# Down weights of the experts issued from ScalarE's DMA queue instead of SyncE's

**Profiler page.** One profiled execution on the slowest core, in us unless ns is written; L12 is line 12 of the kernel. 1 busy time (PEld: TensorE's weight loads), 2 busy tenths in 40 slices (PEclk: granted clock), 3 DMA queues, 4 the chain that ended last, 5 costly groups with the idle time before them and its releaser, 6 DMA issues. The chain is left out here.

```text
span 1051.9 us, 14867 instructions
## 1 busy us (share of the span) xinstructions
PE 907.5 (86%) x5957; PEld 581.6 (55%) x5957; DVE 429.8 (41%) x906; ACT 303.1 (29%) x542; POOL 198.6 (19%) x214
## 2 busy tenths in 40 slices
PE   6999998878699999989979999999659999777750
PEld 4775886555566666534669999744533444322220
DVE  4728996656428595312035422111341111111106
ACT  5435332455536776621300000011201111100002
POOL 0333330321012334423510000000111111011010
PEclk9999999899989999999989999999759999999995
DMA  9220221223267997999956550195359999999946
GB/s 327 94 92 1 94 71 43 61 61 117 85 221 261 341 372 306 356 411 354 395 185 177 184 185 21 26 341 205 109 206 395 414 413 413 414 413 414 404 167 238
DMA packets 87844, 246.87 MB, mean 235 GB/s; under 512 B 13088, under 2 KB 40928, under 8 KB 75360
## 3 DMA queue, kind: packets, MB, share of 16 engines
q1 hardware_dynamic: 66448, 144.45, 37.0%
q0 software_dynamic: 20560, 99.24, 25.0%
q10 hardware_dynamic: 768, 2.23, 0.6%
HBM read 238.50 MB, written 15.77 MB: 242 GB/s over the span
## 5 line engine op out<-in xcount | busy, mean ns | idle before, releaser
L1337 PEld LDWEIGHTS bank<-consts,ring 128*128 128x128 f32 x704 | 78.1, 143 | 38.6 <-ACT kT_s L1580 36.3
L1580 ACT COPY kT_s<-bank 128x1024 f32<-128x1024 f32 (+1 forms) x90 | 85.5, 996 | 45.7 <-PE bank L1337 45.7
L2357 PE MATMUL bank<-early,obT 128*64 128x512 f32 x352 | 82.0, 614 | 14.6 <-DMA early<-in_w_e_up 13.3
L1337 PE MATMUL bank<-consts,ring 128*128 128x128 f32 x704 | 89.5, 281 | 2.4 <-PEq L238 1.9
L2565 DVE TENSOR_TENSOR uT<-uT,bank 128x256 f32<-128x256 f32 x16 | 6.7, 421 | 182.2 <-ACT uT L2414 182.2
L491 POOL TENSOR_TENSOR w_lo<-w_raw,w_hi 128x512 fp32r<-128x512 f32 x37 | 49.1, 1329 | 105.0 <-ACT w_hi L534 105.0
L878 PE MATMUL bank<-w_hi,hT_hi_p 128*128 128x512 f32 x160 | 65.4, 408 | 0.0
L2357 PEld LDWEIGHTS bank<-early,obT 128*64 128x64 f32 x352 | 27.7, 141 | 66.8 <-issue 53.3
L878 PE MATMUL bank<-w_lo,hT_hi_p 128*128 128x512 f32 x160 | 62.5, 391 | 0.0
L878 PE MATMUL bank<-w_hi,hT_lo_p 128*128 128x512 f32 x160 | 62.4, 390 | 0.0
L2010 PE MATMUL bank<-w_o,uT 128*128 128x512 f32 x128 | 55.6, 593 | 2.6 <-PEq L251 2.6
(11 more groups left out here) (384 smaller groups left out, 1693.8 us busy)
## 6 DMA issues: line engine op xcount, KB each, us to landing
early<-in_w_e_gate SPq DMA_DIRECT2D x44, 512.0 KB, 13.8
early<-in_w_e_up SPq DMA_DIRECT2D x44, 512.0 KB, 16.5
early<-in_w_e_down SPq DMA_DIRECT2D x12, 1024.0 KB, 13.7
w_raw<-in_w_in SPq DMA_DIRECT2D x10, 1024.0 KB, 7.4
early_gates<-in_w_e_down SPq DMA_DIRECT2D x10, 1024.0 KB, 19.0
w_o<-in_w_e_gate SPq DMA_DIRECT2D x20, 512.0 KB, 13.5
w_o<-in_w_e_up SPq DMA_DIRECT2D x20, 512.0 KB, 15.8
uT<-in_w_e_down SPq DMA_DIRECT2D x10, 1024.0 KB, 14.5
```

Of the source, the lines that this page charges most:

```text
L1337: last = nc.tensor.transpose(bank[:, u, e * P:(e + 1) * P], ring[:, slot, at:at + P], ident)
L1580: nc.scalar.copy(kT[:, n % 2, u, :], bank[:, u, :]).then_inc(kT_kept, 1)
L2357: last = nc.tensor.matmul(bank[half(u), 2, :].rearrange("r (c n) -> r c n", c=2), xT[:, slot % 2, k, half(u)], gate_up_at(s, slot)[:, u, : ...
```

**Old kernel.**

| | us |
|---|---|
| median of 3 runs | 1060.15 (1057.28 to 1061.99) |
| profiled execution, its own time | 1053.66 |
| profiled execution, span | 1051.9 |
| TensorE busy | 907.5 (86%) |
| ScalarE busy | 303.1 (29%) |
| down product of pair 0 begins | 792.00 |
| down product of pair 15 begins | 1014.17 |

**Task.**

```
def run(args):
    t, e = args
    xb = x_pad[t]
    hdn = jax.nn.silu(xb @ w_gate[e]) * (xb @ w_up[e])
    return hdn @ w_down[e]

yb = lax.map(run, (slot_t.reshape(n_blk, MOE_BLK), blk_e))
y = jax.ops.segment_sum(yb.reshape(P, D) * slot_w[:, None], slot_t, num_segments=N + 1)[:N]
```

**Change tried.** SyncE no longer issues the down weights of pairs 3 and up. ScalarE issues them in its own DMA queue: those of pair p+3 right behind its copy of the output of pair p. In the loop ScalarE reads the two expert numbers into registers itself and issues the down weights before its sigmoid; it doesn't wait for the gate and up weights to land. What is loaded, and into which buffer, stays as it was, and so does everything else.

```diff
@@ block.sync
                 for q in range(2):
                     sp.wait_ge(gu_done, 2 * (p - NGU) + q + 1)
                     load_gate_up(sp, s, a, p, q)
-                sp.wait_ge(y_done, p - NWD + 1)
-                load_down(sp, s, a, p)
             sp.wait_ge(turns_ready, 1)
             turns = sp.value_load(nturn[0:1, 0:1], min_val=1, max_val=1 + MAXOB // 2)
             with sp.Fori(0, turns) as i:
...
                 sp.wait_ge(gu_free, i + 1)
                 for q in range(2):
                     load_gate_up(sp, s, a, LAST, q, e)
-                sp.wait_ge(y_done, LAST - NWD + 1)
-                sp.wait_ge(down_free, i + 1)
-                sp.wait_ge(s.gate_up_in[LAST % NGU][0], i * 64 + 64 * (LAST // NGU + 1))
-                load_down(sp, s, a, LAST, e)
...
@@ block.scalar
                 keep(p, y_done, p + 1)
+
+                if NGU <= p + NWD < LAST:
+                    load_down(act, s, a, p + NWD)
             act.wait_ge(turns_ready, 1)
             turns = act.value_load(nturn[0:1, 0:1], min_val=1, max_val=1 + MAXOB // 2)
             with act.Fori(0, turns) as i:
+                e = [act.value_load(be[0:1, bass.ds(2 * i + u, 1)], min_val=0, max_val=NE - 1) for u in range(2)]
+                act.wait_ge(y_done, LAST - NWD + 1)
+                act.wait_ge(down_free, i + 1)
+                load_down(act, s, a, LAST, e)
                 act.wait_ge(gu_free, i + 2)
                 sigmoid()
```

**Predicted.** The prediction took the expert stage to be bounded by DMA traffic from about 790 us. The last down weights landing 4.8 us later, with all behind them moved along, gave 1060.15 + 4.8 = 1065 us, range 1058 to 1070.

**Outcome.** The edit cost 0.72% of the run time.

The kernel with the change took 1065.22 us (median; 1062.96 to 1072.76), where the kernel before took 1057.28 us in the same series of runs; the ratio is 1.0072, 95% interval 1.005 to 1.0095. That is 7.6 us more (5.3 to 10.0). The profiled execution has a span of 1061.2 us against 1051.9. These 9.3 us are more than the medians differ, since the profiled execution of the kernel before was a quick one: 1053.66 us, under all nine of this series (lowest 1055.46).

The account below looks back on a forecast made before the run.

Parts of the forecast that it names:

- order: Late in the expert stage, pair 14's down weights go ahead of its gate and up weights, which come 5.1 us later.
- tail: Last pair's down weights issue at about 1011.6, behind pair 14's copy and register loads, landing at 1018.7: 4.8 us later.
- the full stretch: Expert stage from about 790 us, bounded by DMA traffic at 414 GB/s; same bytes moved, so it can't get shorter.
- The other side: Near the stage's end, queues fill idle slots at 1000 to 1003, pair 14 undelayed: 5 us sooner, 1054.5; faster 0.09.

**Why the prediction was right, and where its sizes were off.**

The forecast was 1065 us, 4.8 us slower than before, in the range of 1058 to 1070; measured were 1065.22 us and 7.6 us more than the kernel before beside it (5.3 to 10.0). Slower by more than half a per cent, which is what came (0.72%), had been given a chance of 0.46, hardly more than the 0.45 for less than that. That the median was met to 0.2 us is luck: the forecast started from 1060.15 us for the kernel before, which took 1057.28 in this series, and its loss was 2.8 us too small; the two cancel. The direction and the two causes, order and tail, were right. In the traces the last down product began 5.7 us late where 4.8 were forecast, and it took 1.6 us longer, which the forecast didn't have.

**The main cause.** The stage is bound by the bytes of weights, and the change moves the same bytes. What it changes is who lands first. About half of the loss is order: down weights, which nobody needs yet, pass gate and up weights for which TensorE waits (9.9 us late at pair 13, 3.6 at the end). The other half is the tail: the last pair's down weights are issued only behind the output copy of the pair before, when the DMA engines have run empty, so that TensorE waits 2.1 us for them, and the last product runs at a lower clock (1.6 us), for which no run shows the reason. With only the last load put back on SyncE the kernel was 0.35% slower than before (0.07 to 0.62), and with only that load moved to ScalarE also 0.35% (0.19 to 0.51). Together that is 0.70%, and the whole change cost 0.72%; the intervals are wide, so the halves are rough.

**The bandwidth.** The forecast said that the change can't shorten the full stretch. Right: 413 GB/s from 950 to 980 us against 414 before. The Trainium skill says in "DMA: Bandwidth & Descriptors", section "Issuing engines are not separate DMA queues", that loads from several engines run on the same 16 DMA engines and interleave, and that only issue time is saved. The trace agrees by these two rates.

**The order.** The forecast let one pair of down weights, 5.1 us, go ahead of pair 14's gate and up. The mechanism was right; the place and the size were not. Two pairs go ahead of pair 13's, as they had of pair 7's (a wait of 6.87 us at 890.12), and pair 14 waits for nothing. The second half of pair 13's gate and up, counted from the first down product, and the last down product:

| kernel | pairs of down weights moved ahead of pair 13's | second half of pair 13 | last down product |
|---|---|---|---|
| before | 0 | 183.68 | 222.17 |
| only the last load on ScalarE | 0 | 183.23 | 223.47 |
| all but the last on ScalarE | 2 | 193.15 | 225.35 |
| the change | 2 | 193.59 | 227.85 |
| all early, the last too | 3 | 199.71 | 234.14 |

A pair of down weights is 2.1 MB, 5.1 us at 414 GB/s; two make 10.1 (9.5 and 9.9 measured) and three 15.2 (16.0 measured, in the slowest execution of that kernel). In the trace of the change the last piece of the up weights of pair 13 was issued at 959.19 us and took 28.15 us, while pair 14's down weights were issued 8.3 us later on ScalarE (967.48) and landed after 8.5 and 12.7 us, so they overtook them. The Trainium skill says in "DMA: Bandwidth & Descriptors", section "Queues, rings and completion order", that each DMA engine goes round robin between the queues for which it has work; what the trace shows of the overtaking agrees.

Most of the 10 us is won back: TensorE needs 32.2 us from the second half of pair 13 to the last down product when it waits for nothing (1022.77 - 990.57, with the last load back on SyncE), where it took 38.5 us in the kernel before, waiting for most of the loads. So 9.9 us of delay leave 3.6 at the end (193.59 + 32.20 - 222.17). The forecast had the copy of pair 14's output end 5.1 us later than before, at 1008.1 us. It ended at 1011.3, which on the count from the first down product is 6.5 us later.

**The tail.** The forecast gave 3.5 us to the register loads, from SyncE's chain before the change (981.4 to 984.9). That was misread: 984.89 is the fourth weight load behind them, and the first was issued at 983.44, after 2.0 us:

```profile
983.44 0.36 SPq L2140 DMA_DIRECT2D early<-in_w_e_gate  x1
```

On ScalarE the issue came 1.3 us after the copy's end, at 1012.66. The forecast gave 7.1 us from issue to landing, 5.1 of transfer and 2 around it, which stood in no row; it took 8.7. The two errors nearly cancel: from the copy's end to the last down product it was 10.3 us, where 10.6 were forecast. TensorE had the last hidden rows transposed from 1018.47 on and would have begun the down product 1.1 us later, at 1019.6, as at pair 14 (1005.45 to 1006.56); it began at 1021.64, a wait of 2.1 us. The product took 5.25 us and not 3.65, with a granted clock of 0.58 from 1021 to 1024 us; these 1.6 us the forecast put at nothing. The sum: 3.6 + 2.1 + 1.6 = 7.3 of the 7.6 us.

**The other side.** The forecast's way to a faster kernel was that the two queues fill the idle DMA slots near the end while pair 14 isn't delayed. They were not filled: the share was 0.03 from 1009 to 1012 us, since the last load stood behind a copy. The price of 5 us was too high as well: a share of 0.28 over the 3 us from 1000 to 1003 leaves 2.2 us idle. Issuing that load early, behind the copy of pair 12, did away with TensorE's wait for it, and the kernel was still 0.83% slower than before (0.48 to 1.17), with pair 13 held up by three pairs of down weights. That also refutes the theory that the late last load alone is at fault.

**Still open.** Whether ScalarE's queue costs something by itself, apart from order, was not isolated. The rates speak against it (413 GB/s with it, 414 without), and so does the table, where the delay goes with the number of pairs moved ahead. Two attempts to keep the queue and restore the order missed it: issued behind the sigmoid of the pair before, the first loads came too late to fill the DMA engines (385 GB/s early in the stage) and the rest still overtook, 1.2% slower; issued behind the copy of the pair before, the down weights were late themselves, with waits of 4 to 6 us for them, 1.3% slower. Issuing the down weights one pair closer from the middle on left the kernel 0.45% slower (0.22 to 0.68), against 0.35% with only the last load put back on SyncE: no gain that can be told. In its trace two pairs still went ahead at pair 12, 10.0 us, and only one at pair 14, 4.9 us. Why the last product ran at the lower clock is open too.

**What to carry to other kernels.**

In a stage that is bound by bytes, as this one is (413 GB/s with the change, 414 without), one queue in order of need is a schedule, and a second queue is a way around it: here loads that weren't needed yet landed 8.5 and 12.7 us after their issue, while the one that was needed took 28.15 us. Before moving a load, ask which load the compute engine waits for next, and how many bytes will pass it; divide by the rate. And look at what stands ahead of the last load in the new engine's program: here an output copy left the DMA engines nearly empty (a share of 0.03) for 3 us at the end.

**What the runs showed that was not expected.**

- A delay in the middle of a stage that is bound by bytes came back in part: 9.9 us at pair 13 were 3.6 us at the end, as the late weights were followed by pairs that had all landed (13.0 us from down product to down product instead of 15.9 to 17.5).
- The last down product took 5.23 to 5.35 us in the change and in five of the six experiments, and 3.65 before and with only the last load put back on SyncE, in one trace of each. The granted clock was 0.50 to 0.58 in those stretches, near 1.2 GHz and not 2.4. TensorE had been idle for 2.66 us in the change and for 2.47 us with only the last load moved, but only for 0.61 us right before it in the four others, as it was with the last load put back, where the product took 3.65. So the wait for the last load alone doesn't account for the clock, and the cause was not settled.
- With the down weights issued from ScalarE behind the copy of the pair before, 13.0 and 14.3 us passed from issue to product, for 2.1 MB that are worth 5.1 us at the full rate: beside SyncE's full queue the second one had a share of the engines, and neither all nor none.
